# Decoder-layer kernel: the compressed-cache page loads of the decode attention move from the GpSimd DMA queue to the SyncE queue

**Trace summary.** One profiled execution on the slowest core, in us unless ns is written; L12 is line 12 of the kernel. 1 busy time (PEld: TensorE's weight loads), 2 busy tenths in 40 slices (PEclk: granted clock), 3 DMA queues, 4 the chain that ended last, 5 costly groups with the idle time before them and its releaser, 6 DMA issues. The chain is left out here.

```text
span 2231.3 us, 35777 instructions
## 1 busy us (share of the span) xinstructions
PE 2003.6 (90%) x13239; PEld 1450.1 (65%) x13239; DVE 811.1 (36%) x1898; ACT 656.8 (29%) x1446; POOL 127.8 (6%) x260
## 2 busy tenths in 40 slices
PE   5999978984999899999999999799986799996986
PEld 3775445442344755556777776699964799995764
DVE  2001144344021066753444444211125545554344
ACT  2112000121000267653434443211113355552232
POOL 0000000000000000002111110000002011110002
PEclk8999989995999589999999999799998799997998
DMA  8452111462520020005666653222231123321221
GB/s 295 166 183 95 38 44 39 150 227 94 160 95 32 13 80 2 1 27 184 190 194 201 196 182 106 67 76 76 77 117 58 39 81 88 94 77 47 67 76 68
DMA packets 189091, 228.63 MB, mean 102 GB/s; under 512 B 21591, under 2 KB 142364, under 8 KB 188691
## 3 DMA queue, kind: packets, MB, share of 16 engines
q1 hardware_dynamic: 180030, 197.88, 27.8%
q0 software_dynamic: 8960, 29.37, 4.2%
HBM read 211.68 MB, written 23.85 MB: 106 GB/s over the span
## 5 line engine op out<-in xcount | busy, mean ns | idle before, releaser
L199 PE MATMUL ps<-h_high,up_split_weights 128*128 128x272 f32 x1408 | 235.8, 290 | 6.5 <-DVE h_low L187 6.5
L199 PEld LDWEIGHTS ps<-h_high,up_split_weights 128*128 128x128 f32 x1408 | 199.7, 190 | 6.6 <-issue 6.6
L237 PE MATMUL ps<-weights,h_fm 128*128 128x512 f32 (+1 forms) x400 | 175.0, 598 | 9.5 <-DMA rope_table<-in_rope 9.5
L2341 PE MATMUL ps<-ffn_out_split_weights,ffn_out_split_lhs 128*128 128x512 f32 (+1 forms) x660 | 157.2, 401 | 5.6 <-DVE ffn_out_y L2397 5.6
L1462 PE MATMUL ps<-dc_segments_fm,cmp_w_sb 64*128 64x128 f32 x2048 | 147.1, 283 | 0.2 <-DVE dc_segments_fm L1501 0.2
L2341 PEld LDWEIGHTS ps<-ffn_out_split_weights,ffn_out_split_lhs 128*128 128x128 f32 (+1 forms) x660 | 116.3, 177 | 47.5 <-issue 7.6
L199 PE MATMUL ps<-h_low,up_split_weights 128*128 128x272 f32 x704 | 145.9, 289 | 0.0
L237 PEld LDWEIGHTS ps<-weights,h_fm 128*128 128x128 f32 (+1 forms) x400 | 69.4, 176 | 114.3 <-issue 104.7
L1462 PEld LDWEIGHTS ps<-dc_segments_fm,cmp_w_sb 64*128 64x128 f32 x2048 | 124.7, 187 | 21.0 <-issue 21.0
L1582 POOL DMA_DIRECT2D weights<-in_cache_cmp_kv x112 | 60.4, 539 | 1263.6 <-issue 1263.6
L598 PE MATMUL ps<-h_fm,weights 128*128 128x272 f32 x512 | 124.0, 402 | 1.6 <-ACTq L653 1.6
(11 more groups left out here) (448 smaller groups left out, 3080.9 us busy)
## 6 DMA issues: line engine op xcount, KB each, us to landing
slc_pages<-in_cache_slc_kv SPq DMA_DIRECT2D x256, 128.0 KB, 2.2
weights<-in_cache_cmp_kv POOLq DMA_DIRECT2D x112, 256.0 KB, 3.7
weights<-in_w_in SPq DMA_DIRECT2D x13, 2048.0 KB, 7.8
weights<-in_w_up SPq DMA_DIRECT2D x44, 512.0 KB, 4.6
ada_rest_weights<-in_w_ada SPq DMA_DIRECT2D x16, 1024.0 KB, 7.4
weights<-in_w_down SPq DMA_DIRECT2D x10, 1024.0 KB, 5.1
mlstm_fm_then_residual<-in_state_C SPq DMA_DIRECT2D x8, 1024.0 KB, 6.2
out_s_C<-c_new SPq DMA_DIRECT2D x8, 1024.0 KB, 8.6
```

Source lines behind the costliest of these rows:

```text
L199: last = pe.matmul(out(half), a[:, k, c0:c0 + P], b[:, k, half * HALF:(half + 1) * HALF], start=k == 0 and n == 0, stop=k == KT - 1 and n ...
L237: last = pe.matmul(ps[0:rows(t), (at + t) % 5, 0:width], lhs[:, k, cols(t)], w[:, k, c0:c0 + width], start=k == 0, stop=k == ktiles - 1)
L2341: last = pe.matmul(s.ps[0:rows(t), t, :], x[:, k, cols(t)], w[:, k, :], start=k0 + k == 0 and term == 0, stop=k0 + k == ktiles - 1 and ter ...
```

**Timings so far.**

- median of 3 runs: 2226.58 us (2223.11 to 2232.96)
- profiled execution: its time, its span: 2232.96 us, 2231.3 us
- TensorE (PE) busy, over the span: 2003.6 us, 90%
- VectorE, ScalarE, GpSimd busy: 811.1, 656.8, 127.8 us
- bytes by SyncE's and by GpSimd's DMA queue: 197.88 MB, 29.37 MB
- mean granted clock of TensorE: 0.926 of full
- one steady decode sequence, 1098 to 1150 us: TensorE busy 49.95 of 52.00 us, DMA engines 0.63 busy

**Task.**

```python
DEC_BATCH = 8; DEC_SEQ = 4; PAST_LEN = 2048; PAGE_SIZE = 128; CMP_STRIDE = 16
def compress(kv, w1, pe, w2):
    B, S = kv.shape[:2]
    nseg = S // CMP_STRIDE
    seg = kv[:, :nseg * CMP_STRIDE].reshape(B, nseg, CMP_STRIDE, 2, A_KV_HEADS, A_HEAD_DIM)
    first = jnp.einsum('bnskgd,ksde->bnkge', seg[:, :-1], w1[:, :CMP_STRIDE])
    second = jnp.einsum('bnskgd,ksde->bnkge', seg[:, 1:], w1[:, CMP_STRIDE:])
    pe_bias = jnp.einsum('ksd,ksde->ke', pe, w1)
    hid = jax.nn.gelu(first + second + pe_bias[:, None, :])
    return jnp.einsum('bnkge,kef->bnkgf', hid, w2)

def nsa_sample(q, gates, qpos, kv_cmp, kv_slc, kv_win, past_kv, cmp_w1, cmp_pe, cmp_w2):
    past_cmp, past_slc, win_buf = past_kv
    full_cmp = jnp.concatenate([past_cmp, kv_cmp], axis=1)
    full_slc = jnp.concatenate([past_slc, kv_slc], axis=1)
    win = jnp.concatenate([win_buf, kv_win], axis=1)
    ...
    out = nsa_block(q, gates, qpos, compress(full_cmp, cmp_w1, cmp_pe, cmp_w2), to_blocks(full_slc), win, win_pos)
```

**Change tried.** The GpSimd program of the stage is removed and its page loads are put into SyncE's program, between the loads of keys and values. They wait for the same events of TensorE as before, and signal the semaphores that the pages of sequence 0 also use. The loads for sequence 1 stand behind the keys and values of sequence 0. In the loop, the first half of the pages for sequence i+2 stands ahead of the keys of sequence i+1, and the second half between those keys and the values of sequence i+1. The last turn of the loop, which has no more pages to load, is written out.

```diff
-def load_pages(eng, s, b, h, loaded):
+def load_pages(sp, s, b, h):
...
-        page = eng.value_load(s.ptab[0:1, bass.ds(b * NPAGE + pg, 1)], min_val=0, max_val=cache.shape[1] - 1)
-        eng.dma_start(pages[:, pg, :], cache[0, bass.ds(page, 1)].rearrange("o n x g d -> (o n) (x g d)")).then_inc(loaded, 16)
+        page = sp.value_load(s.ptab[0:1, bass.ds(b * NPAGE + pg, 1)], min_val=0, max_val=cache.shape[1] - 1)
+        sp.dma_start(pages[:, pg, :], cache[0, bass.ds(page, 1)].rearrange("o n x g d -> (o n) (x g d)")).then_inc(s.cmp_in[h], 16)
...
             for h in range(2):
-                load_pages(sp, s, 0, h, s.cmp_in[h])
+                load_pages(sp, s, 0, h)
...
-        later_in = [sem(n) for n in ("next_pages_in", "next_late_pages_in")]
...
+            def next_pages(i, h):
+                sp.wait_ge(comp.turned, i * comp.turns + comp.turns // 2 * (h + 1))
+                load_pages(sp, s, i + 1, h)
+
             load(0, 0, keys_in)
             load(0, 1, values_in)
-            with sp.Fori(0, NB - 1) as i:
+            next_pages(0, 0)
+            next_pages(0, 1)
+            with sp.Fori(0, NB - 2) as i:
+                next_pages(i + 1, 0)
                 sp.wait_ge(k_turned, i * KU + KU)
                 load(i + 1, 0, keys_in)
+                next_pages(i + 1, 1)
                 sp.wait_ge(weighed, i + 1)
                 load(i + 1, 1, values_in)
+            sp.wait_ge(k_turned, (NB - 1) * KU)
+            load(NB - 1, 0, keys_in)
+            sp.wait_ge(weighed, NB - 1)
+            load(NB - 1, 1, values_in)
...
-        @block.gpsimd
-        def _(pool):
-
-            with pool.Fori(0, NB - 1) as i:
-                for h in range(2):
-                    pool.wait_ge(comp.turned, i * comp.turns + comp.turns // 2 * (h + 1))
-                    load_pages(pool, s, i + 1, h, later_in[h])
-
...
-                            pe.wait_ge(later_in[u // 2], b * HALF_IN + HALF_IN)
+                            pe.wait_ge(cmp_in[u // 2], b * HALF_IN + 2 * HALF_IN)
```

**Effect.** The edit cost 3.0% of the run time.

The changed kernel takes 2297.35 us (median of 4 runs, 2286.39 to 2300.66) against 2226.82 us before (4 runs). The ratio is 1.0305, with a 95% interval of 1.0264 to 1.0347: it is slower by 3%.

The account below looks back on a forecast made before the run. SyncE's queue was taken to become the limit, at 56.1 us per sequence against TensorE's 49.2. Steady part 32.5 us plus head 13 us, about 45.5, on 2226.6 gave 2272 us, range 2254 to 2288 us.

Parts of the forecast that it names:

- That the queue would become the limit: Decode stage, SyncE's queue: 16 added page issues take 18.2 us against some 11 us idle, so keys come up to 6.9 us late.
- The head of the stage, 13 us: Start of decode: first pages, issued behind sequence 0's keys and values, land half a set near 1044.5, 13 us later.
- The queue's need of 56.1 us per sequence: SyncE's queue in decode: keys 19.8, values 18.1 and pages 18.2 us sum to 56.1, against TensorE's 49.2 us.
- The forecast for the steady part: Starts of sequences 2 to 6: keys late by 6.9 us each, 5 x 6.9 - 2 = 32.5 us.
- The 2 us of slack: Steady part of decode: slack shortens the first overrun of SyncE's queue by about 2 us.
- The strongest way to no loss: SyncE's queue: 1.1 us between issues is GpSimd transfer pressure, under 0.9 without; ends near 2228 us; within 0.5%: 0.06.
- That slower matmuls behind the waits would be absorbed: Steady part of decode: TensorE may run slower after waits, but the gap there absorbs it; no time added.

**Why the prediction was right in kind and wrong in size.**

The main cause: SyncE's queue needs about 1.1 us for each page transfer whose number is looked up. It now issues 50 transfers per sequence in place of 34, and with the branch back a whole turn of its loop takes 60.2 us where TensorE needs 49.5. The keys come late at the starts of sequences 2 to 6. With the look-ups of the stage's own loads taken out, and every transfer left as large, in the same order and on the same queue, the kernel took 2229.54 us, a ratio of 0.9991 to the kernel before; with the page transfers narrowed to a sixteenth and the look-ups left in, it took 2301.48.

- **That the queue would become the limit** was right. The prediction read a rest of some 11 us per sequence in the queue before and 18.2 us of new issues. After, the queue has no rest in the steady sequences, and TensorE waits for keys five times, 46.4 us together, at the five sequences named.
- **The head of the stage, 13 us**, was right. The pages of sequence 1 stand behind the keys and values of sequence 0. From the first matmul of the compression MLP's second product (for sequence 0) to the key loads of sequence 1 it is 33.0 us before and 45.9 after, 12.9 us more. That the number fits so well is in part luck: the first half landed 11.6 us after the queue had come free (1026.90 to 1038.46), where 12.5 was reckoned, and slower matmuls behind the wait of 12.0 us added the other 0.9. With SyncE's loop written out, returning these loads alone to GpSimd took 13 us off this stretch, and 11 us (by the medians) to 16 (by the ratios) off the kernel.
- **The queue's need of 56.1 us per sequence** was the step that failed: it is 60.2. The sum added the lengths of groups of issues: keys 19.8, values 18.1, pages 18.2. Measured in one sequence of 60.4 us, keys took 20.4 and pages 17.9; but values, from their first issue to the first issue behind the branch, took 22.1. The way back to the top of the loop had been put at nothing. It is 3.8 us from the last values issue to the next page issue: a standstill of 2.6 us behind the branch, and the look-up and register work ahead of the next issue. That work was there before the change too and hid in the queue's rest. The standstill was not: behind the branch of the loop before there are 0.3 us, so no row of the kernel before shows it.
- **What the omission cost.** The forecast for the steady part was 32.5 us. From the key loads of sequence 1 to those of sequence 7 it was 297.6 us before and 349.9 after, 52.3 us more, so 19.8 us were missing: about four fifths of the gap to the measured median (2297.35 against 2272). With the same loop moved by 33 instructions, which took the standstill away, this stretch was 334.2 us, 36.6 more than before. So 15.7 of the 19.8 us hang on where the loop lies, and 4.1 on the rest. Head and steady part make 65.2 us in the traces; the medians differ by 70.5, and the interval of the ratio, 59 to 77 us, holds both.
- **The 2 us of slack** that the prediction took off the first overrun had no row behind them, and they did not show there: from the keys of sequence 1 to those of sequence 2 it is 60.8 us, against 49.2 before. The last of the six intervals, in which only one half of the pages is left to issue, is the one that shrank, from 50.3 to 48.1 us.
- **What the standstill is.** Moving the same loop by 33 instructions, with look-ups put in far ahead of the stage where the queue is idle, took the kernel from 2297.35 to 2281.62 us and a sequence from 60.2 to 57.0. The pause fell to 0.2 us, and the five instruction fetches of 8 KB per sequence went. In the changed kernel one of the five falls into the 2.6 us of standstill (1174.5 to 1177.1 us). So the pause belongs to where the loop lies in the queue's program, not to what it does. The Trainium skill, "Runtime: NRT & Kernel Launch", section "Instruction fetch mechanics", says that an engine's instruction memory is a small first-in first-out store filled by sequential prefetch, and that a taken branch whose target is outside its present window has to wait for a fetch. The traces agree in kind: fetches in each turn with 2.6 us of standstill, none with 0.2 us.
- **The strongest way to no loss**, that the 1.1 us between issues was pressure from GpSimd's transfers, was wrong: without those transfers 16 issues still take 17.18 us, and it fell to 7.6 only when the look-ups went.
- **That slower matmuls behind the waits would be absorbed** held. The granted clock of TensorE after, in the wait, right behind it, and in the rest of that sequence (window, us, busy of the engines, clock, DMA share, GB/s):

```profile
1139.50:1148.30 8.80, 0.01 (x1) 0.00 (x0) 0.36 (x2) 0.00 (x0) 0.00 (x0) 0.52 0.37 107
1148.30:1154.10 5.80, 5.79 (x24) 4.32 (x24) 1.45 (x5) 2.61 (x6) 0.00 (x0) 0.55 0.77 222
1154.10:1186.00 31.90, 30.64 (x312) 22.67 (x312) 16.87 (x47) 10.90 (x19) 0.00 (x0) 1.00 0.50 151
```

After 8.8 us of waiting TensorE runs for some 6 us at 0.55 of full clock, near its lower level of 1.2 GHz, and then at 1.00, which is 2.4 GHz. Four transposes take 1.11 us there and 0.66 later. This makes the next wait shorter, not the sequence longer, because the queue sets the pace: in the steady part TensorE was busy 6.6 us longer (294.2 against 287.6), and with the 46.4 us of waits for keys that makes up the 52.3 us by which this part grew, within 1 us. At the head it is not separate either: before the change the same place ran slowly too (0.58 from 1031 to 1037 us), behind a wait of 3.3 us.

How the time divides, from runs that change one thing each (times per steady sequence): 60.2 us as changed, 57.0 with the loop moved in the program, 54.8 with the loop written out, 49.5 with no look-ups, which is also that of the kernel before. Of the 2.2 us between the second and the third, 0.6 is the way back itself, 1.4 us with the loop moved and 0.8 written out. The rest is taken, by argument, to be address arithmetic on the loop's register, spread over 48 look-ups at about 0.03 us each; no run isolates it.

**What to carry to other kernels.**

Before work is moved to a queue, add up that queue's whole turn, from one issue to the same issue a turn later, with the look-ups, register work and the branch back; the lengths of the groups leave out what now hides in its idle time. Here that would have given about 57 us in place of 56.1; the other 3 us came from where the new, longer loop lies in the queue's program, which only a trace of the changed kernel showed, so look there for a standstill behind the branch. A queue with rest in every turn is free only up to that rest: here 16 look-ups and issues of 1.1 us did not fit into 11 us. And loads that do not depend on others should not stand behind 34 issues of another kind at the start of a stage: that alone cost 13 us.

**What the runs showed of the hardware that was not expected.**

- The same loop of 331 instructions on SyncE's queue had 2.4 to 2.7 us of standstill behind each branch but the last in the changed kernel, and 0.2 to 0.3 us with 33 more, or with 96 fewer, instructions ahead of it. Both shifts are nearly the same place modulo 128 instructions (33 and 32), and the instruction fetches seen in the loop are of 8 KB; which places are good was not mapped further. The loop of 217 instructions in the kernel before also had 0.2 to 0.3 us.
- Of the 1.1 us from one looked-up page transfer to the next on SyncE, the issue with a fixed page number is 0.48 us ((7.62 - 0.43) / 15). The rest, 0.6 us, is reading the table, its checks and the address; the table read alone is 0.27 us.
- Cutting 16 transfers per sequence from 256 to 16 KB brought no gain in the one run made (60.4 us per sequence against 60.2), although the DMA engines were 0.52 busy in a steady sequence before the cut and 0.32 after it.
